# Six slots instead of three in the ring of split weights of the experts, cut four units ahead

**Profile.** One profiled execution on the slowest core, in us unless ns is written; L12 is line 12 of the kernel. 1 busy time (PEld: TensorE's weight loads), 2 busy tenths in 40 slices (PEclk: granted clock), 3 DMA queues, 4 the chain that ended last, 5 costly groups with the idle time before them and its releaser, 6 DMA issues.

```text
span 1591.6 us, 22188 instructions
## 1 busy us (share of the span) xinstructions
PE 1523.2 (96%) x8107; PEld 1308.5 (82%) x8107; DVE 1223.9 (77%) x1047; ACT 1001.6 (63%) x839; POOL 22.6 (1%) x30
## 2 busy tenths in 40 slices
PE   7999989999899889999999999999999999999995
PEld 6898789999788668888888888888888888887884
DVE  4589664545644678888888889889889888888886
ACT  3565544334355357777777777777777777776773
POOL 2000100000000000000000000000000000000000
PEclk9999999999899899999999999999999999999998
DMA  9542455654543249999999999999998998998990
GB/s 326 180 150 89 151 198 181 203 193 159 185 136 126 68 156 371 370 333 354 378 340 339 378 345 330 382 349 343 365 377 315 373 364 326 372 361 304 367 382 40
DMA packets 196386, 440.03 MB, mean 276 GB/s; under 512 B 7007, under 2 KB 29599, under 8 KB 196352
## 3 DMA queue, kind: packets, MB, share of 16 engines
q1 hardware_dynamic: 193904, 431.33, 75.2%
q0 software_dynamic: 2448, 8.23, 1.7%
HBM read 438.42 MB, written 1.11 MB: 276 GB/s over the span
## 4 chain that ended last, share of the span: by engine, by line
PE 80%; DVE 10%; issue 5%; ACT 4%; DMA 1%; DVEq 0%; ACTq 0%; SPq 0%
PE ps L1310 78%; DVE w_lo L777 3%; ACT w_hi L494 2%; PE ps L1741 1%; DVE arena L1241 1%; DMA raw<-in_even_w_in_dram 1%; ACT t_hi L717 1%; DVE stat L854 1%; DVE xn L862 1%; DVE xn L869 0%; DVE xn L882 0%; PE ps L1400 0%; ACT L717 0%; DVE t_lo L783 0%; DVE aT_lo L1104 0%
## 5 line engine op out<-in xcount | busy, mean ns | idle before, releaser
L777 DVE TENSOR_TENSOR w_lo<-raw,w_hi 128x2048 fp32r<-128x2048 f32 x408 | 925.5, 2289 | 185.3 <-ACT w_hi L494 185.3
L494 ACT ACTIVATE w_hi<-raw 128x2048 fp32r<-128x2048 f32 x408 | 781.2, 1918 | 203.6 <-PE ps L1310 198.0
L1310 PE MATMUL ps<-w_hi,t_hi 128*128 128x512 f32 x1096 | 437.3, 399 | 9.2 <-DVE t_lo L783 3.7
L1310 PE MATMUL ps<-w_hi,t_lo 128*128 128x512 f32 x1096 | 429.8, 392 | 0.0
L1310 PE MATMUL ps<-w_lo,t_hi 128*128 128x512 f32 x1096 | 429.5, 392 | 0.0
L1310 PEld LDWEIGHTS ps<-w_hi,t_hi 128*128 128x128 f32 x1096 | 207.4, 189 | 54.0 <-issue 5.9
L1310 PEld LDWEIGHTS ps<-w_hi,t_lo 128*128 128x128 f32 x1096 | 207.3, 189 | 44.3
L1310 PEld LDWEIGHTS ps<-w_lo,t_hi 128*128 128x128 f32 x1096 | 207.7, 190 | 40.6
L1310 PE MATMUL ps<-t_hi,w_hi 128*128 128x256 f32 x672 | 195.4, 291 | 7.7 <-DVE w_lo L992 3.1
L1310 PE MATMUL ps<-w_hi,aT_hi 128*128 128x512 f32 x496 | 194.0, 391 | 0.0
L1310 PE MATMUL ps<-t_lo,w_hi 128*128 128x256 f32 x672 | 193.6, 288 | 0.0
(11 more groups left out here) (209 smaller groups left out, 950.9 us busy)
## 6 DMA issues: line engine op xcount, KB each, us to landing
raw<-in_moe_w_in_dram SPq DMA_DIRECT2D x224, 1024.0 KB, 7.0
raw<-in_moe_w_down_dram SPq DMA_DIRECT2D x112, 1024.0 KB, 7.0
raw<-in_ffn_w_in_dram SPq DMA_DIRECT2D x22, 1024.0 KB, 5.3
raw<-in_even_w_in_dram SPq DMA_DIRECT2D x17, 1024.0 KB, 10.2
raw<-in_odd_w_qkv_dram SPq DMA_DIRECT2D x12, 1024.0 KB, 5.0
raw<-in_ffn_w_down_dram SPq DMA_DIRECT2D x11, 1024.0 KB, 4.8
raw<-in_even_w_out_dram SPq DMA_DIRECT2D x6, 1024.0 KB, 4.8
raw<-in_odd_w_out_dram SPq DMA_DIRECT2D x4, 1024.0 KB, 4.7
```

What stands on the lines that cost most here:

```text
L494: act.activation(w_hi[:, n % CUT, :], raw[:, n % RAW, :], ACT.Copy).then_inc(hi_done, 1)
L777: dve.tensor_tensor(w_lo[:, n % CUT, :], raw[:, n % RAW, :], w_hi[:, n % CUT, :].bitcast(F32), ALU.subtract).then_inc(lo_done, 1)
L1310: return pe.matmul(o, a, b, start=start, stop=True, skip_group_check=True)
```

**Old kernel.**

- time, median of 3: 1591.86 us
- the profiled execution: its own time: 1593.43 us
- its span in the profile: 1591.6 us
- TensorE busy: 1523.2 us (96%)
- VectorE busy: 1223.9 us (77%)
- ScalarE busy: 1001.6 us (63%)
- chain that ended last: TensorE 80%, VectorE 10%, issue 5%, ScalarE 4%
- VectorE lo, 128x2048: 408 of mean 2289 ns
- ScalarE hi, 128x2048: 408 of mean 1918 ns
- granted TensorE clock: 0.984 of full

**Reference program.**

```python
def moe_swiglu(x, w_router, w_in, w_down):
    logits = (x @ w_router).astype(jnp.float32)
    top_val, top_idx = lax.top_k(logits, MOE_TOPK)
    gates = jax.nn.softmax(top_val, axis=-1)
    combine = jnp.sum(jax.nn.one_hot(top_idx, N_EXPERTS, dtype=jnp.float32) * gates[..., None], axis=-2)

    def per_row(args):
        xr, cr = args
        g, u = jnp.split(jnp.einsum('sd,edf->sef', xr, w_in), 2, axis=-1)
        act = jax.nn.silu(g) * u * cr.astype(xr.dtype)[..., None]
        return jnp.einsum('sef,efd->sd', act, w_down)
...
```

**Change tried.** In the experts the split ring has six slots, each for hi and lo. The room is in the arena, a scratch area, whose expert buffers move behind `gb`. `cuts_until(finished)` issues cuts until four units are cut beyond those that `finished` counts, and returns how many cuts stand beyond it. It is called ahead of `silu`, `gate`, `act_turned`, `act_lo` and after `gathered`. Two more units are cut ahead of the first expert. `gate` works in place, in the buffer that Silu wrote.

```diff
+CUT_MOE = 6
+AHEAD = 4
...
+        cut_hi = [w_hi[:, i, :] for i in range(CUT)] + [spare[:, i, :] for i in range(3)]
+        cut_lo = [w_lo[:, i, :] for i in range(CUT)] + [spare[:, i, :] for i in range(3, 6)]
+
+        def cut_slot(n):
+
+            return n % (CUT if n < UNITS_MOE else CUT_MOE)
+
+        def cuts_until(cut, last, at=0):
+
+            made = [at + AHEAD]
+
+            def until(finished):
+                while made[0] < min(finished + AHEAD, 42 if last else 42 + AHEAD):
+                    cut()
+                    made[0] += 1
+                return made[0] - finished
+
+            return until
...
             def expert(last=False):
-                out_parts()
-                hi()
-                hi()
-                silu()
-                hi()
-                hi()
+                cuts = cuts_until(hi, last)
+                out_parts(cuts(0))
+                silu(cuts(2))
+                cuts(4)
                 act_turned()
-                with rounds(act, FE_STEPS - 1, {unit: 6, a_c: 1, t_c: 1}):
-                    hi()
-                    hi()
-                    silu()
-                    for _ in range(4):
-                        hi()
+                with rounds(act, FE_STEPS - 2, {unit: 6, a_c: 1, t_c: 1}):
+                    cuts = cuts_until(hi, False, 4)
+                    silu(cuts(6))
+                    cuts(10)
                     act_turned()
+                cuts = cuts_until(hi, last, 34)
+                silu(cuts(36))
+                cuts(40)
+                act_turned()
                 gathered()
-                if not last:
-                    hi()
-                    hi()
+                cuts(42)
 
             act.wait_ge(zeroed, 2)
             gathered()
+            hi()
+            hi()
...
             gathered()
+            lo()
+            lo()
 
             def expert(last=False):
+                cuts = cuts_until(lo, last)
+                cuts(0)
                 out_parts()
-                lo()
-                lo()
+                cuts(2)
                 add_back()
...
-                lo()
-                gate(1)
-                lo()
+                gate(cuts(4))
                 act_lo(ps[:, 2, :])
...
-                with rounds(dve, FE_STEPS - 1, {unit: 6, s_c: 1, t_c: 1}):
-                    for _ in range(4):
-                        lo()
-                    gate(2)
-                    lo()
-                    lo()
+                with rounds(dve, FE_STEPS - 2, {unit: 6, s_c: 1, t_c: 1}):
+                    cuts = cuts_until(lo, False, 4)
+                    gate(cuts(8))
+                    cuts(10)
                     act_lo(ps[:, 2, :])
+                cuts = cuts_until(lo, last, 34)
+                gate(cuts(38))
+                cuts(40)
+                act_lo(ps[:, 2, :])
                 gathered()
-                if not last:
-                    lo()
-                    lo()
+                cuts(42)
```

More of the change, by code:

```diff
@@ L146, in trunk @@
         zt = sb("zt", [P, 512], BF16)
-        arena = sb("arena", [P, 17200])
         rel33 = sb("rel33", [BUCKETS + 1, OH])
@@ L170, in trunk @@
         runs = sb("runs", [1, 2], mybir.dt.int32)
+        with nc.sbuf_tensor("arena", [P, 17200], F32) as arena:
+            pass
+        spare = sb("spare", [P, 6, UNIT], F32R)
         def area(at, n):
@@ L210, in trunk @@
         s_sb = area(14848, 512)
-        acc = area(0, TT * D).rearrange("p (t c) -> p t c", t=TT)
-        Pm = area(2048, TT * P).rearrange("p (t j) -> p t j", t=TT)
+        a_m = area(16640, 512)
+        acc = area(14336, TT * D).rearrange("p (t c) -> p t c", t=TT)
+        Pm = area(16384, TT * P).rearrange("p (t j) -> p t j", t=TT)
         y_hi = t_hi[:, 1024:2048]
@@ L491, in hi @@
                 act.wait_ge(raw_in[n % RAW], turn)
-                if unit.loops or n >= CUT:
-                    act.wait_ge(w_used, unit.at(CUT - 1))
-                act.activation(w_hi[:, n % CUT, :], raw[:, n % RAW, :], ACT.Copy).then_inc(hi_done, 1)
+                if n < UNITS_MOE + CUT - 1:
+                    if unit.loops or n >= CUT:
+                        act.wait_ge(w_used, unit.at(CUT - 1))
+                elif not unit.loops and n < UNITS_MOE + AHEAD:
+                    act.wait_ge(w_used, UNITS_MOE)
+                else:
+                    act.wait_ge(w_used, unit.at(CUT_MOE - 1))
+                act.activation(cut_hi[cut_slot(n)], raw[:, n % RAW, :], ACT.Copy).then_inc(hi_done, 1)
                 unit.up()
@@ L711, in gathered, with out_parts @@
                     act.activation(xg_hi[:, 4 * b:4 * b + 4, :].rearrange("p c j -> p (c j)"), ps[:, 6 + b, :], ACT.Copy).then_inc(xg_h, 1)
-            def out_parts(ahead=2):
+            def out_parts(ahead):
                 act.wait_ge(w_used, unit.at(ahead))
@@ L717, in out_parts, with silu @@
                     act.activation(y_hi[:, 512 * b:512 * b + 512], ps[:, 4 + b, :], ACT.Copy, scale=cj[:, 0:1]).then_inc(yh, 1)
-            def silu():
-                act.wait_ge(w_used, unit.at(2))
+            def silu(ahead):
+                act.wait_ge(w_used, unit.at(ahead))
                 act.wait_ge(a_dve, a_c.at())
                 a_c.up()
-                act.activation(s_sb, ps[:, 0, :], ACT.Silu).then_inc(s_act, 1)
+                act.activation(a_m, ps[:, 0, :], ACT.Silu).then_inc(s_act, 1)
             def expert(last=False):
-                out_parts()
-                hi()
-                hi()
-                silu()
-                hi()
-                hi()
-                act_turned()
-                with rounds(act, FE_STEPS - 1, {unit: 6, a_c: 1, t_c: 1}):
-                    hi()
-                    hi()
-                    silu()
-                    for _ in range(4):
-                        hi()
+                cuts = cuts_until(hi, last)
+                out_parts(cuts(0))
+                silu(cuts(2))
+                cuts(4)
+                act_turned()
+                with rounds(act, FE_STEPS - 2, {unit: 6, a_c: 1, t_c: 1}):
+                    cuts = cuts_until(hi, False, 4)
+                    silu(cuts(6))
+                    cuts(10)
                     act_turned()
+                cuts = cuts_until(hi, last, 34)
+                silu(cuts(36))
+                cuts(40)
+                act_turned()
                 gathered()
-                if not last:
-                    hi()
-                    hi()
+                cuts(42)
             act.wait_ge(zeroed, 2)
             gathered()
+            hi()
+            hi()
             act.wait_ge(rt_dve, 5)
@@ L752, in _ @@
             expert(last=True)
-            out_parts(ahead=0)
+            out_parts(0)
             norm_root(3, 0)
@@ L776, in lo @@
                 dve.wait_ge(hi_done, unit.at())
-                dve.tensor_tensor(w_lo[:, n % CUT, :], raw[:, n % RAW, :], w_hi[:, n % CUT, :].bitcast(F32), ALU.subtract).then_inc(lo_done, 1)
+                slot = cut_slot(n)
+                dve.tensor_tensor(cut_lo[slot], raw[:, n % RAW, :], cut_hi[slot].bitcast(F32), ALU.subtract).then_inc(lo_done, 1)
             def transposed_lo(n):
@@ L1245, in gate @@
                 dve.wait_ge(w_used, unit.at(ahead))
-                dve.tensor_tensor(a_sb, s_sb, ps[:, 1, :], ALU.mult).then_inc(a_dve, 1)
+                dve.tensor_tensor(a_m, a_m, ps[:, 1, :], ALU.mult).then_inc(a_dve, 1)
             gathered()
+            lo()
+            lo()
             def expert(last=False):
+                cuts = cuts_until(lo, last)
+                cuts(0)
                 out_parts()
-                lo()
-                lo()
+                cuts(2)
                 add_back()
@@ L1302, in arrive @@
             def arrive():
-                slot = unit.n % CUT
+                slot = cut_slot(unit.n)
                 unit.up()
@@ L1355, in project @@
                                 slot = arrive()
-                            w = [a[:, slot, :].rearrange("p (k n) -> p k n", k=4) for a in (w_hi, w_lo)]
+                            w = [a[slot].rearrange("p (k n) -> p k n", k=4) for a in (cut_hi, cut_lo)]
                         for k in range(4):
@@ L1416, in out_products @@
             def out_products(m, n, slot, u, t, before=0, last=False):
-                w = [a[:, slot, :].rearrange("p (k n) -> p k n", k=2) for a in (w_hi, w_lo)]
+                w = [a[slot].rearrange("p (k n) -> p k n", k=2) for a in (cut_hi, cut_lo)]
                 toks = slice(t * P, t * P + P)
@@ L1614, in ffn_up @@
                     slot = arrive()
-                    w = [a[:, slot, :].rearrange("p (k n) -> p k n", k=KC) for a in (w_hi, w_lo)]
+                    w = [a[slot].rearrange("p (k n) -> p k n", k=KC) for a in (cut_hi, cut_lo)]
                     for j in range(2):
@@ L1740, in turn @@
                 for c in range(4):
-                    ins = pe.transpose(ps[:, 2, c * P:c * P + P], a_sb[:, c * P:c * P + P], ident)
```

(1 more changed line is left out.)

**Forecast.** The prediction took TensorE to bound the kernel inside an expert; later gate, 8 x 2.2 + 2.5, about 20 us, plus up to 12 us of clock drops and little back from the ring, gave 1621 us, range 1607 to 1628.

**Outcome.** Change in run time: +2.0%.

The changed kernel takes 1623.21 us (median of 4 runs, 1621.22 to 1624.32); the kernel before, run beside it, 1591.17 us (1589.87 to 1592.27). The ratio is 1.020, with a 95% interval of 1.0183 to 1.0218: 2% slower.

A forecast was written before the change was run, and what follows sets the result against it.

The forecast's parts named there:

- What bounds the kernel: Inside an expert TensorE is busy all 60 us of a mid-expert stretch; it waits once, in the first step.
- Gate comes later: First step of each expert: two lo's instead of one before gate delay gate and turn 2.3 us, or about 2.0.
- The first expert: There the two added cuts also stand ahead of out_parts, some 2.5 us more.
- The clock: With about 2.5 us of idling, seven more experts probably drop: seven times 1.7 us, 12 us more, less if only some.
- What the ring gives back: Small: none of TensorE's idling ends with a late weight unit worth more than tenths.
- The sum: Over the experts: 8 x 2.2 + 2.5, about 20 us, with 12 us more from the clock.

**Why the prediction was right, and where it was wrong.**

The main cause of the measured outcome is the second weight cut that the change puts between add_back and gate in the first step of each expert. With that one cut moved behind gate, and all else as changed, the kernel took 1604.5 us instead of 1623.2 us, and the stage of the experts lost 19.1 of its 32.2 added us: 13 us of TensorE waiting for gate (18.0 to 5.0 us), the rest almost all clock drops behind those waits. The second cause is where the three new slots lie: a matmul that streams weights from them starts every 233.8 ns instead of 227, with no wait in sight. This costs about 14 us (56 steps of 17.04 instead of 16.79 us).

In the stage of the experts the sum is: waits for gate +13.8, slower matmuls about +14, clock drops about +7, one wait for out_parts in the first expert +1.0, late weight units gone -4.7; together 31, measured 32.2.

- **What bounds the kernel.** The forecast had TensorE as the bound inside an expert, and nothing long over silu and gate in the first step. Right: all but 1.0 us of TensorE's added waiting is there, in eight places.
- **Gate comes later.** Forecast 2.0 to 2.3 us an expert and 2.5 more in the first, 20 us in all. Right in kind, too large in size: gate and the first expert's wait for out_parts came to 14.8 us. In the middle experts gate starts 14.51 us after the first up matmul instead of 12.97, 1.54 later and not 2.2, since out_parts starts half a us earlier: ScalarE's table load is done before TensorE's last down ends. Of the 1.54 us TensorE used 0.17 itself, its own work having become slower. The first expert met the forecast: turn comes 4.8 us later, counted from the product with the zero tile, against 4.7.
- **The clock.** Forecast a drop in all of the seven experts that had none, 12 us, "less if only some do". Three of them dropped. A drop was priced at 1.7 us, from the length of single matmuls; by the time from turn to turn the one of the kernel before cost 1.1 us (18.47 us instead of 17.38). After the change two cost 1.5 us each, and those of the first and the last expert, behind waits of 4 us, 2.7 and 2.5: 8.3 us against 1.1 before. After the same wait of 1.66 us the clock fell in two of six experts. The Trainium skill (TensorE: Matmul & The Clock Gate, Part 1: The HAM clock gate) says that the window in which the activity is judged runs freely and takes no notice of the kernel; by that rule, equal waits may end either way, and the trace agrees with its two drops in six.
- **What the ring gives back.** Forecast as next to nothing, since no idling ended with a late unit "worth more than tenths". Each was worth 0.6 us, and there were eight: 4.7 us, all gone with six slots, and back at 4.5 us in the run with three slots at the new place.
- **What failed: that the matmuls would run at the same rate.** The sum took TensorE's 16.79 us a step as given and had no term for new slots that are read more slowly. About 14 us came from there. The total was forecast at 1621 us and measured at 1623.2 because errors cancelled: the terms for gate and clock were 10 us too large, the 4.7 us that the ring gave back were not in the sum, and these 14 us were missing. The near hit is partly luck.

That the place makes the new slots slow is shown: with the old ring of three and the old order, moved to the new place, a step took 17.23 us and the kernel 1609.9 us. It is not traffic of the other engines either: in the changed kernel, while ScalarE, VectorE and the DMA stood still, a matmul from a new slot still started every 233.3 ns. Why this place is slow stays open. The new slots start 32 bytes past a multiple of 64. The kernel before became slower when its own slots were given such an offset and the buffers behind them one of 64 bytes (17.24 us a step, 1612.1 us), but taking it away from the new ones gave only 0.04 us a step. Nor is it height alone: with all six slots below byte 134464 a step took 16.92 us, and a matmul about 229 ns from the three lowest and 228 from the other three. Whether it is the slot's address by itself or how it lies to the other operand, the one that is loaded into the array ahead, no run here tells.

With the second cut behind gate and that best layout the kernel took 1597.9 us, still 0.5% over before. The step is still 0.13 us longer than 16.79, about 7 us over 56 steps, and the first expert's added cuts are still ahead of out_parts; that eats the 4.7 us that the ring gives.

**What to carry to other kernels.**

A deeper ring pays what its late units cost, here 4.7 us, and not more; before filling it, look at which short instruction of the filling engine is waited for next, and put the fills behind it. Working "four ahead" at a fixed point of the program turned one 2.29 us fill into 19 us over eight experts. When a ring grows into another part of the memory, compare the spacing of back-to-back matmuls that read the old slots and the new ones: a difference of 7 ns is invisible in the waits, and was 14 us here.

**What the runs showed of the hardware that was not expected.**

- A float32 matmul of 128x512 at full clock started every 227 ns with weights at byte 65664, every 233.3 ns with the same buffers 32 bytes further (and those behind them 64), 233.2 ns at byte 159488 and 229.0 ns at byte 16512. Nothing in the instruction or in the waits differs, and with all other engines and the DMA idle a slow one was no faster (233.3 ns).
- The length of a short wait did not decide the clock drop. In the eight traces together TensorE's waits of 1.6 to 2.1 us ahead of turn were followed by a drop in 9 of 21 cases, those of 4 us in 4 of 4, those under 0.5 us in none of 39. With one lo ahead of gate the first expert's wait of 1.77 us was followed by a drop, the last expert's 1.86 us was not. Windows of that run, after the first turn and after the last expert's:

```profile
588.00:590.00 2.00, 2.00 (x7) 1.58 (x6) 2.00 (x2) 1.93 (x2) 0.00 (x0) 0.57 0.94 259
590.00:592.00 2.00, 2.00 (x7) 1.54 (x6) 1.93 (x10) 2.00 (x2) 0.00 (x0) 0.58 1.04 390
...
1471.00:1473.00 2.00, 2.00 (x10) 1.64 (x10) 2.00 (x2) 1.86 (x2) 0.00 (x0) 1.00 0.86 232
1473.00:1475.00 2.00, 2.00 (x10) 1.60 (x9) 1.93 (x10) 2.00 (x2) 0.00 (x0) 1.00 1.05 382
```
